# Four more full-height TensorE products per unit in the indexer's score stage of a hybrid decoder step

## The chip, the cores and the metric

The kernel runs on one core of one Trainium2 chip. The metric is the device time of one execution in microseconds (us), lower is better. The time before is the median of three runs, and one further execution was taken with the hardware profiler.

## What is computed

One inference step of a two-layer decoder for a prompt of 512 tokens and a group of 8 samples with a past of 1024 tokens each; model width 1024, 16 heads of 64, all in float32. Layer 0 uses indexer-sparse attention, layer 1 forgetting attention; each is followed by a gated MLP with a convolution. The change lies in layer 0, where an indexer scores every key for every query before attention and keeps the best:

```python
def dsa_attend(q, iq, iw, qpos, k, v, ik, kpos, n_sel):
    dots = jnp.einsum('bqhd,bsd->bqhs', iq.astype(f32), ik.astype(f32))
    score = jnp.einsum('bqhs,bqh->bqs', jax.nn.relu(dots), iw.astype(f32))
    causal = kpos[None, :] <= qpos[:, None]
    score = jnp.where(causal[None], score, -jnp.inf)
    top_score, idx = lax.top_k(score, n_sel)
    ...
```

There are 8 indexer heads of width 64 (`NIH`, `HD`), so a product of an indexer query with the indexer keys contracts over 64 rows.

## The kernel before, in words

Each engine has its own program, and semaphores tie them together. The step is a row of stages, and most end in a barrier of all engines (`phase_end`): inputs and the first part of the adaLN matrices, the projections of layer 0 ("head"), the indexer's scores, top-k, attention over the prompt, attention over the samples, output projection, MLP, and the same for layer 1 without the indexer.

The large projections (L494, and L1016 for the queries inside attention) split each float32 number into a high and a low part of type fp32r and sum three products of parts. `wH` holds the high part of the weights, 128 rows; ACT writes it (L472). The trace shows one matmul and one weight load for such a product, and two of each for a product of plain float32.

The score stage on TensorE is `pe_score`. It goes over 24 units, 3 query tiles (`qt` 1 to 3) by 8 heads. A unit's product (L834) takes 64 rows of `iqT` as the stationary part and moves 256, 384 or 512 columns of `ikT`, by query tile, into one of the banks 0 to 3 in turn. ACT applies relu (L870) and VectorE multiplies by the head's weight and accumulates (L905, L907); from the fifth unit on a product waits for the relu of four units earlier (`sc_relu`).

Between the units the same loop does the samples' share: in every third unit `turn(b)` transposes one sample's indexer keys from the cache with four 128 by 128 products (L817, bank 4), and in the next unit `dots(b - 1)` multiplies the sample before with two products of 64 rows and 512 columns (L824, banks 6 and 7). ACT copies the transposed keys (L862), POOL gathers the caches' pages into two slots of the ring (L410) as `turn` frees them and masks the queries (L891). The stage opens and closes with products of zeros (L828, L842) and ends with the samples' weighted score (L851), which VectorE copies (L921). Bank 5 isn't used in this stage.

Then VectorE runs top-k (L932, L933), 48 rounds, while TensorE multiplies 18 panels of the adaLN matrices (L518, L526). After a barrier attention begins: ACT splits the query weights into `wH` (L472), and each of the four head groups runs 16 units with a product of 68 rows (L1042), transposes (L1051), products with V (L1060) and, in three of the four groups, a part of the next group's query projection (L1016) put between by a list written out by hand (`QPARTS`). The samples' attention follows with transposes (L1276) and products with narrow stationary tiles (L1289).

Of the kernel before, what the change touches and what calls it, by code (L numbers as in the profile page):

```python
# [23 lines left out]
P = 128  # L24
# [28 lines left out]
PC = 256  # L53
# [131 lines left out]
def build(nc, I, O):  # L185
    with ExitStack() as ctx:
        def sb(name, shape, dt=F32):
            return ctx.enter_context(nc.sbuf_tensor(name, shape, dt))[tuple(slice(0, n) for n in shape)]
# [3 lines left out]
        def S(name):  # L192
            if name not in sems:
                sems[name] = ctx.enter_context(nc.semaphore(name))
            return sems[name]

        ps = ctx.enter_context(nc.psum_tensor("ps", [P, 8, 512], F32))
# [24 lines left out]
        wH = sb("wH", [P, 2, HK, PC], F32R)  # L222
# [111 lines left out]
        def panel_ready(pe, sec, i, j):  # L334
            s, _, full = fill(sec, i, j)
            pe.wait_ge(S(full_name(sec, s)), full)
            return s

        def panel_used(ins, s):
            ins.then_inc(S(f"ring_free{s}"), 1)  # L340
# [16 lines left out]
        class Chain:  # L357

            n = 0
# [448 lines left out]
                pool.wait_ge(S(f"{tag}_cp"), upto(copied, l, t))  # L808


        def pe_score(pe):

            def turn(b):
                s = panel_ready(pe, "kidx", b // 2, b % 2)
                pe.wait_ge(S("sk_evac"), 1 + b * 2)
                for n in range(NPG // 2):
                    ins = pe.transpose(ps[:, 4, n * P:n * P + P], ring[:, s, 2 * n * HD:2 * n * HD + P], ident)  # L817
                panel_used(ins, s)

            def dots(b):  # L820
                pe.wait_ge(S("sk_qz"), b + 1)
                pe.wait_ge(S("sk_evac"), 1 + b * 2 + 2)
                for c in range(2):
                    ins = pe.matmul(ps[:, 6 + c, :], iqz[0:HD, b % 2, :], ikb[0:HD, c * 512:c * 512 + 512], start=False, stop=False)  # L824
                ins.then_inc(S("sk_dots"), 1)

            for c in range(2):
                pe.matmul(ps[:, 6 + c, :], zeros[0:HD, :], const[0:HD, 0:512], start=True, stop=False)  # L828

            for u in range(3 * NIH):  # L830
                qt, h = u // NIH + 1, u % NIH
                if u >= 4:
                    pe.wait_ge(S("sc_relu"), u - 3)
                pe.matmul(ps[:, u % 4, 0:(qt + 1) * P], iqT[0:HD, h, qt * P:qt * P + P], ikT[0:HD, 0:(qt + 1) * P],  # L834
                          start=True, stop=True).then_inc(S("sc_dot"), 1)
                if u % 3 == 1:
                    turn(u // 3)
                if u % 3 == 2 and u >= 3:
                    dots(u // 3 - 1)
            dots(NS - 1)  # L840
            for c in range(2):
                pe.matmul(ps[:, 6 + c, :], zeros[0:HD, :], const[0:HD, 0:512], start=False, stop=True)  # L842
            pe.wait_ge(S("sc_relu"), 3 * NIH)
            pe.matmul(ps[0:64, 3, 0:NS], iqall[0:HD, 0:64], ikT[0:HD, SEQ:TOK], start=True, stop=True).then_inc(S("sk_all"), 1)

            pe.wait_ge(S("sk_iwx"), 1)
            pe.transpose(ps[0:64, 2, 0:NS], iwx[0:NS, :], ident[0:NS, 0:NS]).then_inc(S("sk_iwt"), 1)
            pe.wait_ge(S("sk_rs"), 3)
            pe.wait_ge(S("sk_iwbd"), 1)
            for c in range(2):  # L850
                pe.matmul(ps[0:NS, c, :], iwbd[0:64, :], Rsb[:, c * 512:c * 512 + 512], start=True, stop=True)  # L851
            pe.matmul(ps[0:NS, 2, 16:17], iwbd[0:64, :], Rsb[:, PAST:PAST + 1], start=True, stop=True).then_inc(S("sk_score"), 1)
# [818 lines left out]
        def _(pe):  # L1671
# [27 lines left out]
            for l in range(DEPTH):  # L1699
                if l == 1:  # L1700
                    pe.wait_ge(S("rms_rt"), 3)
                    pe.wait_ge(S("dn0_free"), 4 + KC)
                pe_head(pe, l)
                phase_end(pe, "pe")
                if l == 0:
                    pe_score(pe)
                    phase_end(pe, "pe")
                    pe_ada(pe, "ada0b", NSC, 8)
                else:
                    pe_logf(pe)  # L1710
                phase_end(pe, "pe")
                pe_attn(pe, l)
                phase_end(pe, "pe")
                pe_samp(pe, l)
                phase_end(pe, "pe")
                pe_out(pe, l)
                pe_rms(pe, 2 * l + 1, range(HK, KC))
                pe_up(pe, l)
                pe_down(pe, l)
                pe_rms(pe, 2 * l + 2, range(HK, KC))  # L1720
# [271 lines left out]
```

## Time and profile before

| | |
|---|---|
| median of 3 runs | 1977.87 us (1970.17 to 1978.65) |
| the profiled execution's own time | 1972.86 us |
| its span, first to last instruction | 1970.7 us |
| TensorE busy with matmuls | 1738.1 us, 88% |
| VectorE, ACT, POOL busy | 814.9, 677.3, 148.8 us |
| mean granted TensorE clock | 0.865 of 2.4 GHz |

Times in rows are us from the start of the span unless ns is said. A row of the trace tells the engine (PE is TensorE's matmuls, PEld its weight loads, DVE is VectorE), the line of the kernel, the operation, what it writes and reads, and how often. `64*128 64x256` is a matmul with 64 rows and 128 stationary columns that moves 64 by 256 elements. The granted clock (PEclk) is 1.00 at 2.4 GHz and 0.50 at 1.2 GHz. The time of one matmul overlaps that of the next, so the distance of their starts tells their pace.

### The profile page before, as it was taken

Reading aid. Unit: us, or ns where it says so; the run is one execution under the profiler, and the core shown is the slowest. Engines: PE = TensorE matmul, PEld = TensorE weight load, DVE = VectorE, ACT = ScalarE, POOL = GpSimd, SP = SyncE. Lnnn points to the kernel's source line nnn. Section 1 sums busy time; section 2 is a strip of 40 time slices with the busy share of each in tenths; the row PEclk is TensorE's granted clock in tenths of the full one; section 3 lists DMA queues with packets and bytes.
Section 4 is the critical chain, followed back from the end, with each engine's and each line's share of the span. In section 5 each row is a group of like instructions: output and inputs, shape, how many; then the busy total and the mean of one; then the engine's idle time right before and its main releaser. Section 6 shows DMA issues by size and latency. Waiting matters only on the chain.

```text
span 1970.7 us, 30885 instructions
## 1 busy us (share of the span) xinstructions
PE 1738.1 (88%) x12110; PEld 1491.1 (76%) x12110; DVE 814.9 (41%) x1752; ACT 677.3 (34%) x1212; POOL 148.8 (8%) x294
## 2 busy tenths in 40 slices
PE   4699996888997899999999786889969899999996
PEld 3584356777646799999899775777639899998996
DVE  1232295767532533333334522444232534433443
ACT  3422222433221433333433432444222533334333
POOL 0312001110010100000000021110110100000000
PEclk9695557878588899999999887997779899999998
DMA  6511292001046145444414011101263122322111
GB/s 172 178 58 42 74 300 86 22 0 43 1 171 214 57 158 164 151 150 154 158 44 131 16 55 64 43 0 43 93 228 107 65 86 86 106 75 90 58 61 44
DMA packets 154360, 189.52 MB, mean 96 GB/s; under 512 B 6789, under 2 KB 148269, under 8 KB 149974
## 3 DMA queue, kind: packets, MB, share of 16 engines
q1 hardware_dynamic: 143906, 144.65, 22.9%
q0 software_dynamic: 5600, 36.24, 5.1%
q10 hardware_dynamic: 4768, 7.42, 1.2%
q8 instruction: 61, 1.00, 0.2%
q14 instruction: 25, 0.20, 0.0%
HBM read 183.65 MB, written 4.83 MB: 96 GB/s over the span
## 4 chain that ended last, share of the span: by engine, by line
PE 74%; DVE 10%; issue 7%; ACT 4%; DMA 3%; ACTq 0%; DVEq 0%; POOL 0%; SPq 0%; POOLq 0%
PE ps L494 48%; PE ps L1060 3%; PE ps L1016 3%; PE ps L1042 2%; PE ps L1276 2%; PE ps L834 2%; PE ps L1289 2%; DVE arena L933 2%; PE ps L1318 1%; PE ps L824 1%; DVE small L932 1%; PE ps L518 1%; PE ps L1051 1%; PE ps L577 1%; DVE arena L1217 1%
## 5 line engine op out<-in xcount | busy, mean ns | idle before, releaser
L494 PE MATMUL ps<-hH,wH 128*128 128x260 f32 x2592 | 533.5, 287 | 59.5 <-DVE hL L645 39.0
L494 PE MATMUL ps<-hH,wL 128*128 128x260 f32 x2592 | 528.3, 286 | 0.0
L494 PE MATMUL ps<-hL,wH 128*128 128x260 f32 x2592 | 527.8, 286 | 0.0
L494 PEld LDWEIGHTS ps<-hH,wH 128*128 128x128 f32 x2592 | 406.8, 192 | 67.3 <-issue 65.0
L478 DVE TENSOR_TENSOR wL<-ring,wH 128x1024 fp32r<-128x1024 f32 (+1 forms) x172 | 203.6, 1188 | 557.6 <-ACT wH L472 557.5
L494 PEld LDWEIGHTS ps<-hH,wL 128*128 128x128 f32 x2592 | 406.0, 191 | 0.0
L494 PEld LDWEIGHTS ps<-hL,wH 128*128 128x128 f32 x2592 | 405.7, 191 | 0.0
L472 ACT ACTIVATE wH<-ring 128x1024 fp32r<-128x1024 f32 (+1 forms) x184 | 188.8, 1029 | 585.7 <-PE ps L494 572.9
L1124 ACT ACTIVATE arena<-arena 128x128 f32<-128x128 f32 (+3 forms) x128 | 72.1, 563 | 209.3 <-DVE arena L1203 118.9
L1042 PE MATMUL ps<-arena 68*128 (+4 forms) x256 | 119.6, 563 | 8.8 <-DVE arena L1199 3.0
L1060 PE MATMUL ps<-arena 128*128 (+1 forms) x640 | 109.5, 315 | 15.6 <-ACT arena L1132 15.0
L1060 PEld LDWEIGHTS ps<-arena 128*128 128x128 f32 x640 | 103.6, 236 | 25.5 <-ACT arena L1132 13.8
L1016 PE MATMUL ps<-hH,wH 128*128 128x260 f32 x256 | 65.4, 342 | 31.6 <-DVE wL L478 22.2
L1051 PEld LDWEIGHTS ps<-const,arena 128*128 128x128 f32 x320 | 51.4, 171 | 48.7 <-issue 32.7
L1051 PE MATMUL ps<-const,arena 128*128 128x128 f32 x320 | 70.6, 326 | 3.9 <-ACT arena L1124 3.6
L518 PE MATMUL ps<-ring,cT 128*32 128x256 f32 x768 | 67.7, 498 | 5.3 <-DMA ring<-in_w_ada 2.3
L1016 PEld LDWEIGHTS ps<-hH,wH 128*128 128x128 f32 x256 | 46.9, 226 | 32.9 <-issue 22.3
L1042 PEld LDWEIGHTS ps<-arena 68*128 68x128 f32 x256 | 50.2, 243 | 13.4 <-issue 7.3
L1624 DVE TENSOR_TENSOR hL<-arena,hH 128x2080 fp32r<-128x2080 f32 (+1 forms) x24 | 51.4, 2142 | 19.5 <-ACT hH L1619 19.5
L1132 ACT ACTIVATE arena<-ps 128x128 f32<-128x128 f32 (+3 forms) x128 | 53.8, 421 | 14.1 <-PE ps L1051 13.6
L1016 PE MATMUL ps<-hH,wL 128*128 128x260 f32 x256 | 58.2, 314 | 0.0
L1016 PE MATMUL ps<-hL,wH 128*128 128x260 f32 x256 | 58.2, 313 | 0.0
(255 smaller groups left out, 1880.7 us busy)
## 6 DMA issues: line engine op xcount, KB each, us to landing
ring<-in_w_ada SPq DMA_DIRECT2D x48, 1024.0 KB, 8.6
ring<-in_w_up SPq DMA_DIRECT2D x44, 1024.0 KB, 5.1
ring<-in_w_down SPq DMA_DIRECT2D x16, 1024.0 KB, 5.0
ring<-in_w_in_a SPq DMA_DIRECT2D x8, 1024.0 KB, 6.8
ring<-in_w_down SPq DMA_DIRECT2D x8, 768.0 KB, 4.3
ring<-in_w_in_b SPq DMA_DIRECT2D x6, 1024.0 KB, 5.9
ring<-in_w_o_a SPq DMA_DIRECT2D x4, 1024.0 KB, 7.7
ring<-in_w_o_b SPq DMA_DIRECT2D x4, 1024.0 KB, 8.1
```

What stands on the lines that cost most here:

```text
L472: act.activation(wH[:, h, 0:nk, 0:cols], panel_view(s)[:, HK * h:HK * h + nk, 0:cols], ACT.Copy).then_inc(S("w_hi"), 1)
L478: eng.tensor_tensor(wL[:, h, 0:nk, 0:cols], panel_view(s)[:, HK * h:HK * h + nk, 0:cols], wH[:, h, 0:nk, 0:cols].bitcast(F32), ALU.subtrac ...
L494: ins = pe.matmul(ps[:, 2 * p + half, 0:HT], w[:, h, kc, t * P:t * P + P], mov[:, k0 + kc, half * HT:half * HT + HT], start=(first and kc ...
L518: ins = pe.matmul(ps[q:q + 32, bank, 0:PC], cT[:, kc, :], panel_view(s)[:, kc, :], start=(kc < 4), stop=(kc >= 4))
L834: pe.matmul(ps[:, u % 4, 0:(qt + 1) * P], iqT[0:HD, h, qt * P:qt * P + P], ikT[0:HD, 0:(qt + 1) * P], start=True, stop=True).then_inc(S("s ...
L1016: ins = pe.matmul(ps[:, 2 * QPAIR + half, 0:HT], w[:, h, kc, t * P:t * P + P], mov[:, HK * h + kc, half * HT:half * HT + HT], start=(h + k ...
L1042: pe.matmul(ps[:, u % 2, 0:w], qst[0:K, hh, qt * P:qt * P + P], kaug[0:K, ds(g, 1), 0:w].rearrange("p o t -> p (o t)"), start=True, stop=T ...
L1051: ins = pe.transpose(ps[:, 2 + v % 2, kb * P:kb * P + P], Pr[:, v % 2, kb * P:kb * P + P], ident)
L1060: ins = pe.matmul(ps[:, 4, hh * HD:hh * HD + HD], PT[:, v % 2, kb * P:kb * P + P], Vt[:, kb, ds(g * HD, HD)], start=(kb == 0), stop=(kb == ...
L1124: act.activation(Pr[:, u % 2, 0:w], Sm[:, u % 2, 0:w], ACT.Exp, bias=nm[:, u:u + 1], accum_out=lsum[:, u:u + 1]).then_inc(S("at_p"), 1)
L1132: act.activation(PT[:, v % 2, 0:w], ps[:, 2 + v % 2, 0:w], ACT.Copy).then_inc(S("at_pt"), 1)
L1624: dve.tensor_tensor(hL[:, HK * h:HK * h + nk, :], gT[:, g0:g0 + nk, :], hH[:, HK * h:HK * h + nk, :].bitcast(F32), ALU.subtract)\
```

## The change

A helper `pe_busy` issues n products without a wait and without a semaphore. It is called with n = 4 and bank 5 after each unit's score product, before `turn` and `dots`. The operands are the part of `wH` that the projections left there: 128 rows, 128 stationary columns, 256 moving columns (`PC`), type fp32r. Nothing reads bank 5 in this stage.

```diff
+        def pe_busy(pe, bank, n):
+
+            for _ in range(n):
+                pe.matmul(ps[:, bank, 0:PC], wH[:, 0, 0, 0:P], wH[:, 0, 1, :], start=True, stop=True)
+
         def pe_score(pe):
...
                 pe.matmul(ps[:, u % 4, 0:(qt + 1) * P], iqT[0:HD, h, qt * P:qt * P + P], ikT[0:HD, 0:(qt + 1) * P],
                           start=True, stop=True).then_inc(S("sc_dot"), 1)
+                pe_busy(pe, 5, 4)
                 if u % 3 == 1:
                     turn(u // 3)
                 if u % 3 == 2 and u >= 3:
```

## Rows read from the trace of the kernel before

**Rows 1.** The page: busy time by engine, and the granted clock in 40 slices.

```profile
PE 1738.1 (88%) x12110; PEld 1491.1 (76%) x12110; DVE 814.9 (41%) x1752; ACT 677.3 (34%) x1212; POOL 148.8 (8%) x294
...
PEclk9695557878588899999999887997779899999998
```

**Rows 2.** Stretches: start:end, length, busy of PE, PEld, DVE, ACT, POOL, PEclk, DMA.

```profile
155.00:240.00 85.00, 80.28 (x129) 34.39 (x129) 17.65 (x33) 23.15 (x43) 10.61 (x18) 0.50 0.16 50
...
240.00:290.00 50.00, 49.45 (x354) 26.43 (x355) 46.96 (x127) 13.61 (x50) 0.00 (x0) 0.50 0.95 304
...
401.90:408.70 6.80, 6.73 (x23) 5.39 (x24) 3.07 (x10) 1.08 (x3) 0.00 (x0) 0.50 0.00 0
408.70:412.00 3.30, 3.30 (x16) 3.22 (x15) 2.24 (x8) 1.08 (x3) 0.00 (x0) 0.50 0.00 0
412.00:420.00 8.00, 8.00 (x55) 6.41 (x55) 4.80 (x17) 2.39 (x6) 0.00 (x0) 0.99 0.00 0
490.00:530.00 40.00, 39.40 (x136) 29.96 (x136) 26.40 (x94) 14.02 (x41) 0.00 (x0) 0.50 0.05 23
```

**Rows 3.** The chain that ended last, 154 to 246 us: start, length, what.

```profile
154.96 3.75 PE ps L828 x4
...
169.93 1.71 PE ps L834 x4
...
224.77 0.61 ACT arena L862
...
229.26 3.41 PE ps L842 x4
...
235.08 3.58 PE ps L851 x4
...
238.73 1.21 DVE arena L921
```

**Rows 4.** The waits of 155 to 241 us: who for whom, total, times, longest.

```profile
ACT arena L870 <- PE ps L834: 37.4, 17, 14.1
```

**Rows 5.** TensorE in order of time in the score stage: start, length, what.

```profile
158.51 1.91 PE L834 MATMUL ps<-arena 64*128 64x256 f32 x4
160.35 1.11 PE L817 MATMUL ps<-const,ring 128*128 128x128 f32 x4
161.39 2.93 PE L834 MATMUL ps<-arena 64*128 64x256 f32 x6
...
165.30 1.22 PE L834 MATMUL ps<-arena 64*128 64x256 f32 x2
166.31 3.62 PE L824 MATMUL ps<-arena 64*128 64x512 f32 x4
```

**Rows 6.** The chain, 400 to 414 us, in a head group of attention.

```profile
401.97 1.67 PE ps L1016 x6
...
404.92 0.64 PE ps L1051 x3
405.56 0.75 PE ps L1060 x4
406.30 1.41 PE ps L1016 x6
407.71 1.28 PE ps L1042 x2
```

**Rows 7.** TensorE in order of time at the start of attention.

```profile
305.08 0.64 PE L1016 MATMUL ps<-hH,wL 128*128 128x260 f32 x2
305.51 0.64 PE L1016 MATMUL ps<-hH,wH 128*128 128x260 f32 x2
...
311.24 0.41 PE L1016 MATMUL ps<-hL,wH 128*128 128x260 f32 x2
311.48 0.40 PE L1016 MATMUL ps<-hH,wL 128*128 128x260 f32 x2
```

**Rows 8.** All engines in order of time, 289 to 304 us, after top-k.

```profile
301.52 2.00 ACT L472 ACTIVATE wH<-ring 128x1024 fp32r<-128x1024 f32 x2 [9.60 <-DVEq L383]
```

## The prediction

> **What bounds the kernel now.** I read the page first, then the stretches with their granted clock, then the chain and the waits of the score stage. The page says that TensorE is busy for 88% of the span and that its granted clock is low in some slices, half in the fourth to sixth of 40 [rows 1]. The stretches put a stage to that [rows 2]: from 155 to 240 us, the score stage, TensorE is busy for 80.28 of 85 us and its clock is 0.50, that is 1.2 GHz, all the way. It is not idle and yet slow. The chain of waits runs through TensorE there from 154.96 us on [rows 3]: the opening product of zeros, the score products (L834), the transposes (L817) and the dot products (L824), with one break of about 1.4 us at the end (the ACT copy at 224.77). Then come the closing product, the score of the samples (L851, 3.58 us) and the copy on VectorE, after which top-k begins. The other engines wait for TensorE: ACT 37.4 us for L834 alone [rows 4]. So what TensorE gains or loses here reaches the end. Behind the stage stands top-k on VectorE; the weight split for attention starts only when it is over, at 301.52 [rows 8]. It begins with the last copy of the score stage and so moves with it, as does all that follows. TensorE's ada panels run beside it and move too; they aren't the last to end there.
>
> **The change, part by part.** It removes and moves nothing. It adds 4 products to each of 24 units, 96 in all, each with 128 rows, 128 stationary columns and 256 moving columns of fp32r, and 96 weight loads with them. They have no wait and no semaphore, write bank 5, which nobody reads in this stage, and read wH, which ACT writes again only at 301.52, beyond the barrier. So no engine waits for them by name. But they stand in TensorE's order behind the score product, and behind them stand the transposes, the dot products and the next score product: with TensorE on the chain, every microsecond of theirs is on the path. ACT's relu of the same unit is released before them and isn't delayed.
>
> *The products.* The nearest row is L1016, the same kind with 260 columns. At the low clock two of them start 0.43 us apart from the next two, 305.08 and 305.51 [rows 7], 0.215 us each, so 0.212 for 256 columns. 96 x 0.212 = 20.4 us. At the high clock the starts 311.24 and 311.48 give 0.12 each, 96 x 0.12 = 11.5 us.
>
> *Going from 64 rows to 128 and back.* The score and dot products use 64 rows of the array, the added ones 128. The stage does this already, round each group of transposes [rows 5]. Four score instructions of 256 columns take 1.71 us with nothing between [rows 3], but 1.84 from 158.51 to the transposes at 160.35: 0.13 us. Four transposes take 1.04 us up to 161.39, where L1051's take 0.64 for three [rows 6], or 0.85 for four: 0.19. The two score instructions behind transposes take 1.01 (165.30 to 166.31) in place of 0.85: 0.16. Together 0.48 us for one visit. In 8 units the products stand ahead of transposes and share a visit that is there already; in 16 the visit is new: 16 x 0.48 = 7.7 us. The first load of a new kind of product shows as 1.41 us for six L1016 where their stream is 1.29 [rows 6], 0.12 us; for 24 I take 0.1 each, 2.4 us. Bounds: nothing, because 68 rows beside 128 (L1042 behind L1016 at 407.71) leave no gap in the chain [rows 6], and 24 x 0.6 = 14.4 us, if no visit is shared. I take 10.1, because the 64-row transitions of this very stage are the nearer rows.
>
> The Trainium skill (TensorE: Matmul & The Clock Gate, section "Step-by-step: what each phase is for") says that weight loads are pulled ahead of running products when row groups don't conflict or the spare weight buffer takes them; by that the visits would be free and the sum 20.4 us. Rows 6 agree with it, rows 5 do not, and rows 5 are this stage.
>
> *The clock.* This decides the sign. It is not busy time that the stage lacks. Three stretches show what the engine did while the clock stayed low [rows 2]: the score stage with 64 rows; the ada panels, 128 rows with narrow stationary tiles and small products between, 49.45 of 50 us busy; and the last head group of attention, 490 to 530, where 68-row products alternate with 128-row ones and L1016 is absent. In the groups with L1016 the clock does rise, so full-height products can do it. But how densely must be read where it fails and where it works. From 401.9 to 408.7 there are twelve L1016 (1.67 + 1.41 us in the chain), three L1051 and four L1060 beside two pairs of L1042 of 1.28 us [rows 6]; full-height work fills about 4.5 of some 7 us, and the clock is 0.50 throughout [rows 2]. From 408.7 to 412.0 TensorE does transposes, L1060 and L1016 with no 68-row product between them, and only then does it go to 2.4 GHz (0.99 over the next 8 us) [rows 2].
>
> Now the changed stage at the low clock, in its densest part (first query tile): products 0.85, score 0.85, products 0.85, transposes 0.85, score 0.85, products 0.85, with about 1 us of transitions. That is 3.4 us of full height in about 6.1, thinner than the stretch that stayed low, and then 3.41 us of dot products with 64 rows follow. The longest piece without a 64-row product is products and transposes, 1.7 us, against 3.3 us in the stretch that worked. The second and third query tiles have score products of 1.28 and 1.71 us and are thinner still. I take it that the clock stays at 0.50.
>
> The Trainium skill (same page, section "What's actually happening") says that the engine is throttled by default and that activity releases it. Read as busy time, it would have the score stage at full clock already, the change without use, and the sum 11.5 us; rows 2 show 80.28 us busy at 0.50 and disagree.
>
> **Sum**: 20.4 + 10.1, about 30 us. The profiled execution took 1972.86 us (span 1970.7), which gives 2003; the median of the runs shown is 1977.87, 5 us above it, which gives 2008. I forecast 2005. Its own range: 1970.2 + 20.4 (lowest run, free transitions) = 1991, to 1978.65 + 35 (all transitions new and dearer) = 2014.
>
> **Rivals.**
> *The clock rises in the first query tile and holds* (the other sign). Place: a run of products, score, products, transposes early in the stage; from the point where that piece lifts the clock, everything there halves. Price: from 158.5 to 232.7 TensorE has about 72.7 us of work, which becomes 36.4; the products cost 11.5, the visits 16 x 0.24 = 3.8 (half the cold price), first loads 1.2, and L851 gives back 1.8. That is 72.7 - 36.4 - 16.5 + 1.8 = 21.6 us gained; some 10 us at the low clock ahead of the rise take 5 to 8 of that back (three or four units' products at 1.2 GHz, and work of that time that isn't halved), so 14 to 17 remain: 1956 from the profiled execution to 1964 from the median. Nothing else stops it: ACT has 23.15 us and VectorE 17.65 us of work in the 85 [rows 2], and POOL's gathers follow the transposes. For it: the density is close to that of the stretch at 402, which did rise 3 us later. Against it: it has to come in one of three rounds, and the rounds are thinner than what worked.
> *It rises late, or rises and falls again over the dot products*: part of the loss comes back, 1975 to 1990.
> *The transitions are free*: still slower, 1993 to 1998, inside the forecast's range.
> *The change does not do what it says*: if the products ran in time that TensorE has free, nothing would change, 1978; but it has 5 us free in 85, and those lie at the end.
>
> **How the numbers follow.** Forecast (with free transitions) 0.75, rise early 0.17, rise late or in part 0.07, no effect 0.01. The single number is the forecast's, 2005. To leave out 2 in 10 at most the range takes in the late rise and ends below at 1972; above at 2014. The likeliest case alone has 1991 to 2014. About 0.5%, some 10 us, is what a measurement of this kernel can tell from no change. Slower by more than that: the forecast and a part of the late rises, 0.76. Faster: the early rise, 0.17. Within: 0.07.
>
> **What would show it.** Right: PEclk 0.50 over the whole score stage, which grows from 85 to about 115 us; 96 products with starts 0.21 us apart; 0.1 to 0.2 us more at each change of height; top-k, still some 61 us (240 to 301), beginning about 30 us later. Wrong: any stretch of that stage with PEclk 1.00, above all from the first query tile on, and score products of 512 columns at half their length; the stage would then be about 70 us. If the clock stays low and the stage grows by 20 us only, the transitions were mis-sized.

## The result, and the profile of the changed kernel

| | before | changed |
|---|---|---|
| median of 6 runs each | 1976.51 us (1970.17 to 1979.61) | 2004.42 us (1999.84 to 2008.1) |
| ratio, 95% interval | | 1.0142 (1.0121 to 1.0164): 1.4% slower |
| the profiled execution's own time, and its span | 1972.86, 1970.7 us | 2005.68, 2003.5 us |
| score stage: first zeros to the first MAX8 of top-k | 154.96 to 240.39, 85.4 us | 156.95 to 273.19, 116.2 us |
| from that MAX8 to the end of the span | 1730.3 us | 1730.3 us |

The helper's lines move the numbering. In the changed kernel L814 is the added product, L839 the score product (L834 before), L822 the transposes (L817), L829 the dot products (L824), L833 and L848 the zeros (L828, L842), L857 the samples' score (L851), L868 and L876 ACT's copy of the keys and its relu (L862, L870). In the kernels of the experiments the lines behind L829 can stand one or two further down.

The spans differ by 32.8 us. The stage grew by 30.8; the other 2.0 lie ahead of it, where the profiled execution of the changed kernel came to the stage 2.0 us later (nothing is changed there; in the experiments that change nothing ahead of the stage it begins between 157.6 and 158.5). Behind the stage nothing was gained or lost.

The page, TensorE's busy time and the granted clock in 40 slices of 50 us, against [rows 1]:

```profile
PE 1770.1 (88%) x12206; PEld 1511.9 (75%) x12206; DVE 814.9 (41%) x1752; ACT 676.9 (34%) x1212; POOL 148.8 (7%) x294
...
PEclk9695555877677989999989987898689899999998
```

There are 96 matmuls more, and the low slices reach from the fourth to the seventh. The stretches of the stage and of the start of top-k, with columns as in [rows 2]:

```profile
157.00:190.00 33.00, 33.00 (x77) 18.82 (x78) 4.76 (x11) 5.84 (x13) 5.01 (x8) 0.50 0.11 32
190.00:230.00 40.00, 40.00 (x81) 19.74 (x80) 6.14 (x10) 8.72 (x16) 5.04 (x8) 0.50 0.09 27
230.00:273.00 43.00, 38.12 (x73) 15.66 (x72) 6.74 (x12) 8.65 (x15) 0.58 (x2) 0.50 0.15 49
273.00:280.00 7.00, 7.00 (x55) 3.71 (x56) 6.50 (x22) 1.58 (x5) 0.00 (x0) 0.50 0.56 178
```

The column behind the engines, PEclk, is what decides: 0.50 in every stretch. TensorE is busy without a gap for 73 us at 1.2 GHz, as before.

The chain that ended last, at the start of the stage (start, length, what):

```profile
161.55 1.15 PE ps L814 x4
162.70 1.15 PE ps L839 x2
163.85 1.15 PE ps L814 x4
165.00 0.85 PE ps L822 x4
```

The added products stand on the path themselves. TensorE in order of time, the first units (start, length, what):

```profile
160.49 1.06 PE L839 MATMUL ps<-arena 64*128 64x256 f32 x2
161.48 1.22 PE L814 MATMUL ps<-wH 128*128 128x256 f32 x4
162.63 1.22 PE L839 MATMUL ps<-arena 64*128 64x256 f32 x2
163.78 1.22 PE L814 MATMUL ps<-wH 128*128 128x256 f32 x4
164.80 1.05 PE L822 MATMUL ps<-const,ring 128*128 128x128 f32 x4
165.78 1.22 PE L839 MATMUL ps<-arena 64*128 64x256 f32 x2
166.93 1.22 PE L814 MATMUL ps<-wH 128*128 128x256 f32 x4
```

Read the distances of the starts. A score product of 256 columns streams for 0.85 us (1.71 for two, [rows 3]), and four products for 4 x 0.213 = 0.85. From 160.49 to 161.48 the score product takes 0.99, that is 0.14 more; the products from 161.48 to 162.63 take 1.15, 0.30 more; the next score product stands between two visits and takes 1.15, of which 0.14 is its own change to full height and 0.16 the change back. One visit to 128 rows thus costs 0.14 + 0.30 + 0.16 = 0.60 us besides the stream. Where transposes follow, they share the visit: 1.02 for the products (163.78 to 164.80) and 0.98 for the transposes, which took 1.04 before [rows 5], so only 0.17 - 0.06 = 0.11 us more.

The sum of these: 96 x 0.213 = 20.5, 16 x 0.60 = 9.6, 8 x 0.11 = 0.9; together 31.0 where the stage grew by 30.8.

The waits of the stage (who for whom, total, times, longest), against [rows 4]:

```profile
ACT arena L876 <- PE ps L839: 58.0, 20, 14.1
...
PEld ps L814 <- issue: 25.8, 24, 1.5
```

ACT's wait for the score product grew from 37.4 to 58.0 us. Nobody waits for L814 by name; the 25.8 us ahead of its loads are marked issue, idle time of the load part of TensorE in which it waits for nothing that the profile shows.

### The profile page after: what moved, and what is told of

It is laid out like the page before. It is cut to its first block, busy times and chain, and to the rows that moved or that the text cites. A ratio compares the mean times of both kernels' runs of the same rounds, so it can differ in the third digit from the quotient of the medians.

```text
span 2003.5 us, 31077 instructions
## 1 busy us (share of the span) xinstructions
PE 1770.1 (88%) x12206; PEld 1511.9 (75%) x12206; DVE 814.9 (41%) x1752; ACT 676.9 (34%) x1212; POOL 148.8 (7%) x294
## 3 DMA queue, kind: packets, MB, share of 16 engines
q8 instruction: 62, 1.02, 0.2%
## 4 chain that ended last, share of the span: by engine, by line
PE 74%; DVE 10%; issue 7%; ACT 4%; DMA 3%; ACTq 0%; DVEq 0%; POOL 0%; SPq 0%; POOLq 0%
PE ps L494 47%; PE ps L1066 3%; PE ps L1022 3%; PE ps L1048 2%; PE ps L839 2%; PE ps L1282 2%; PE ps L1295 2%; DVE arena L939 2%; PE ps L829 1%; PE ps L1324 1%; PE ps L814 1%; DVE small L938 1%; PE ps L518 1%; PE ps L1057 1%; PE ps L577 1%
```

## The experiments

Beside the account above, by which the loss is stream plus changes of height at a clock that stays at 1.2 GHz (**theory A**: full-height work lifts the clock only in an unbroken run, longer than the change's, and 64-row work can then hold it), these rivals were tried: **B**, 64-row work gives a lifted clock back at once; **C**, the loss goes with the number of added products and not with the changes of height; **D**, no number of products per unit lifts the clock in this stage; **E**, the change's fours take a lifted clock away; **F**, it is the amount of full-height work that matters, not how it is grouped; **G**, 64-row work can't hold the clock for the length of this stage. All runs but e2, which halves the rows, keep `pe_busy` as in the change; only the calls differ, and the calls of the change are left out unless the diff shows one. Nobody reads what the added products write, and no kernel leaves out any of the computation.

The first batch's kernel before had a median of 1974.77 us (15 runs), the second's 1973.24 (7 runs), the last one's 1973.08 (11 runs).

| run | added products | median us (range) | ratio to before, 95% | stage us | clock in the stage |
|---|---|---|---|---|---|
| e1_burst | 24 at the end of the head | 1968.86 (1965.86 to 1973.67) | 0.9973 (0.996 to 0.9987) | 84.3 | 1.00 to 163.7, then 0.50 |
| e2_half | 4 per unit, 64 rows | 1992.85 (1989.94 to 1996.2) | 1.0104 (1.0078 to 1.0129) | 105.9 | 0.50 |
| e3_two | 2 per unit | 1996.37 (1989.27 to 1999.83) | 1.011 (1.0079 to 1.0142) | 106.0 | 0.50 |
| e4_twelve | 12 per unit | 1983.81 (1981.09 to 1990.15) | 1.0056 (1.0035 to 1.0078) | 95.6 | 1.00 from 166.1 to 241.2 |
| e5_bridge | 24 at the end of the head, 12 at unit 1 | 1946.6 (1946.16 to 1950.8) | 0.9871 (0.9851 to 0.9891) | 55.2 | 1.00 to 199.4 |
| e6_burst_four | 24 at the end of the head, 4 per unit | 1961.37 (1958.25 to 1962.28) | 0.9934 (0.9916 to 0.9952) | 70.2 | 1.00 to 213.7 |
| e7_grouped | 12 in each of 8 units | 1958.47 (1955.76 to 1960.51) | 0.992 (0.9902 to 0.9938) | 67.9 | 1.00 from 167.6 to 212.0 |
| e8_late_burst | 24 at unit 1 | 1947.8 (1944.87 to 1950.4) | 0.9873 (0.9852 to 0.9894) | 61.2 | 1.00 from 166.7 to 204.2 |
| e9_end_bridge | as e5, and 16 ahead of the last dots | 1943.67 (1940.93 to 1974.43) | 0.9872 (0.9823 to 0.9921) | 51.6 | 1.00 to 207.8 |

Behind the stage the profiled executions scatter by some us (from the first MAX8 to the end 1724.1 to 1733.7 us), so the stage is the sharper measure.

### The changes of height: e2_half and e3_two

```diff
 def pe_busy(pe, bank, n):
...
-        pe.matmul(ps[:, bank, 0:PC], wH[:, 0, 0, 0:P], wH[:, 0, 1, :], start=True, stop=True)
+        pe.matmul(ps[:, bank, 0:PC], wH[0:HD, 0, 0, 0:P], wH[0:HD, 0, 1, :], start=True, stop=True)
```

> The four products per unit with 64 rows in place of 128, so that the height never changes between score product, added products and dot products. Theory A with a price for each change of height (0.30 us each way): clock 0.50, the added products cost their stream only, 96 x 0.212 = 20.4 us, total about 1997 us. Theory C (a product costs its stream and an exposed weight load, whatever its height): the same as with full height, about 2006 us.

The same 96 products with 64 rows, in order of time:

```profile
161.46 1.06 PE L839 MATMUL ps<-arena 64*128 64x256 f32 x2
161.96 1.41 PE L814 MATMUL ps<-wH 64*128 64x256 f32 x4
163.17 1.05 PE L839 MATMUL ps<-arena 64*128 64x256 f32 x2
```

One score product and four products take 1.71 us from 161.46 to 163.17: twice 0.85, the stream and nothing else. The stage grew by 105.9 - 85.4 = 20.5, exactly 96 x 0.213. So the other 10.3 us of the change go with the 128 rows, not with the products, their bank or their operands. C falls. (The median lies below the 1997 expected; the four executions reach from 1990 to 1996, and the profiled one, of 1990, is also 6 us shorter behind the stage.)

```diff
-                pe_busy(pe, 5, 4)
+                pe_busy(pe, 5, 2)
```

> Two full-height products per unit in place of four. Theory A with a price for each change of height: 16 units x (0.43 + 0.30 + 0.30) + 8 units x (0.43 + 0.30 - 0.19) = 20.8 us, total about 1997 us, clock 0.50. Theory C: half of what four cost, 15 us, total about 1991 us.

```profile
162.14 0.80 PE L814 MATMUL ps<-wH 128*128 128x256 f32 x2
162.86 1.22 PE L839 MATMUL ps<-arena 64*128 64x256 f32 x2
164.01 0.79 PE L814 MATMUL ps<-wH 128*128 128x256 f32 x2
```

Two products take 0.72 us, 0.43 of stream and again 0.29; the score product after them takes 1.15 as in the change. Half the products save half the stream alone: 48 x 0.213 + 10.5 = 20.7, measured 106.0 - 85.4 = 20.6.

### Can the clock rise here at all: e4_twelve and e1_burst

```diff
-                pe_busy(pe, 5, 4)
+                pe_busy(pe, 5, 12)
```

> Twelve full-height products per unit. Theory A: the clock rises in the first query tile and holds; score stage about 93 us, total 1978 to 1992 us, so less than with four products although three times as many are added. Theory D (the clock cannot be lifted in this stage at all): 24 units with 2.55 us of products and the same changes of height, about 72 us more than before, total about 2048 us.

Two stretches of it, and its first units in order of time:

```profile
158.00:166.00 8.00, 8.00 (x20) 4.68 (x19) 0.36 (x1) 0.39 (x1) 2.87 (x5) 0.50 0.22 66
166.10:241.00 74.90, 73.44 (x384) 49.91 (x384) 15.62 (x26) 20.94 (x39) 7.57 (x12) 1.00 0.16 50
```

```profile
162.28 2.93 PE L814 MATMUL ps<-wH 128*128 128x256 f32 x12
165.13 1.15 PE L839 MATMUL ps<-arena 64*128 64x256 f32 x2
166.22 1.71 PE L814 MATMUL ps<-wH 128*128 128x256 f32 x12
```

After the first twelve the second twelve already run at twice the pace (1.71 us in place of 2.93), and the clock stays at 1.00 for 75 us, until 241.2, behind a wait for ACT (more of it with e9). Three times the work of the change makes the stage 20.6 us shorter than the change does. D falls. It is still 10.2 us longer than with no products, since 288 of them are paid.

```diff
                 pe_head(pe, l)
+                if l == 0:
+                    pe_busy(pe, 0, 24)
                 phase_end(pe, "pe")
```

> 24 full-height products in one piece at the end of the head stage, where TensorE idles about 3 us before the barrier, and none in the score units. Theory A (the clock is lifted by an unbroken run of full-height work, and the 64-row work, once it runs at 2.4 GHz, is busy enough to hold it there): PEclk 1.00 over the score stage from its first microseconds, the stage shrinks from 85 to about 50 us, the total is 1938 to 1950 us. Theory B (64-row work, as the larger share of the time, pulls the clock down again): PEclk back at 0.50 within the first query tile, total 1970 to 1985 us.

Theory A missed here: 1968.86, not 1938 to 1950. In order of time, and its stretches:

```profile
154.31 4.35 PE L814 MATMUL ps<-wH 128*128 128x256 f32 x24
158.89 1.95 PE L833 MATMUL ps<-const,zeros 64*128 64x512 f32 x4 [0.23 <-issue]
160.68 1.02 PE L839 MATMUL ps<-arena 64*128 64x256 f32 x4
163.36 0.85 PE L822 MATMUL ps<-const,ring 128*128 128x128 f32 x4 [1.65 <-DMA ring<-in_cache_kidx_a,idx]
```

```profile
157.00:163.00 6.00, 4.47 (x22) 2.87 (x21) 1.12 (x3) 0.73 (x2) 3.98 (x8) 1.00 0.20 48
164.00:243.00 79.00, 74.11 (x122) 31.36 (x125) 16.65 (x31) 22.34 (x41) 7.56 (x12) 0.50 0.15 47
```

The 24 products lift the clock, and zeros and score products run at twice their pace (1.95 us in place of 3.75). But now TensorE comes to the first transposes before the first gather of indexer keys has landed, stands idle for 1.65 us, and the clock is back at 0.50. At 1.2 GHz this gather was covered. The run leaves two readings: the wait took the clock, or 64-row work did (B). The Trainium skill (TensorE: Matmul & The Clock Gate, section "HAM oscillation — how this bites in real kernels") tells of a kernel whose clock falls back while it waits for transfers between groups of products; that speaks for the first, which the next runs test.

### Was it the wait: e5_bridge and e8_late_burst

```diff
+                if u == 1:
+                    pe_busy(pe, 5, 12)
                 if u % 3 == 1:
                     turn(u // 3)
...
                 pe_head(pe, l)
+                if l == 0:
+                    pe_busy(pe, 0, 24)
```

> The 24 products at the end of the head stage as in the first experiment, and one group of 12 in bank 5 ahead of the first transposes, where that kernel's TensorE stood idle for the first gather; no others. Theory A, mended (the clock fell there because TensorE waited 1.6 us for the gather, not because the work has 64 rows): PEclk 1.00 to the end of the score stage, which takes 48 to 53 us, total 1936 to 1950 us. Theory B (64-row work cannot hold the clock): PEclk 0.50 again within some 10 us of the bridge, total 1960 to 1972 us.

Twelve products fill the time in which TensorE had waited. Stretches, and the end of the stage in order of time:

```profile
157.50:199.00 41.50, 37.97 (x125) 19.28 (x126) 16.08 (x28) 20.42 (x40) 10.81 (x18) 1.00 0.33 102
200.00:212.60 12.60, 9.18 (x19) 2.58 (x21) 1.61 (x6) 2.00 (x3) 0.00 (x0) 0.50 0.00 0
```

```profile
195.24 1.88 PE L829 MATMUL ps<-arena 64*128 64x512 f32 x4
198.58 2.95 PE L829 MATMUL ps<-arena 64*128 64x512 f32 x4 [1.46 <-ACT arena L869]
201.32 3.62 PE L849 MATMUL ps<-const,zeros 64*128 64x512 f32 x4
```

From the bridge on the clock holds through all three query tiles, over score and dot products of 64 rows and transposes alone: B falls. That speaks for the wait as what e1 lost the clock by, though the twelve products that fill it are full-height work too. The stage is 55.2 us, above the 48 to 53 expected, for two reasons that the trace shows: four rounds now wait for ACT's copy of the keys (0.80, 0.59, 0.17 and 0.46 us), and after a wait of 1.46 us for the same copy the clock falls, so that the last dot products, the zeros (3.62 us) and the samples' score run slowly.

```diff
+                if u == 1:
+                    pe_busy(pe, 5, 24)
                 if u % 3 == 1:
                     turn(u // 3)
```

> 24 products in one piece ahead of the first transposes, at the low clock, and no others anywhere. Theory A: they cost 5.1 us at most and lift the clock for the rest of the stage, total 1942 to 1955 us. Theory B: the clock falls again, total 1972 to 1980 us.

```profile
163.40 4.58 PE L814 MATMUL ps<-wH 128*128 128x256 f32 x24
167.81 0.60 PE L822 MATMUL ps<-const,ring 128*128 128x128 f32 x4
```

```profile
158.00:166.00 8.00, 7.99 (x20) 5.09 (x21) 1.05 (x3) 0.77 (x2) 3.07 (x6) 0.50 0.24 66
167.00:200.00 33.00, 30.98 (x107) 15.84 (x105) 12.30 (x22) 17.64 (x35) 7.68 (x12) 1.00 0.27 80
```

A quarter of the change's products, in one piece at one place, makes the kernel 1.3% faster than before: the first part of the stage and the piece itself run at 1.2 GHz until 166.7, the rest at 2.4.

### Grouping or amount: e6_burst_four and e7_grouped

```diff
+                pe_busy(pe, 5, 4)
                 if u % 3 == 1:
                     turn(u // 3)
...
                 pe_head(pe, l)
+                if l == 0:
+                    pe_busy(pe, 0, 24)
```

> The 24 products at the end of the head stage, and the change's own four per unit behind them. Theory A (the 96 products are a loss because they run, and leave the stage, at 1.2 GHz; with the clock already up the same 96 cost about 24 x 0.47 us of stream and 16 x 0.41 us of changes of height): clock 1.00, stage 64 to 68 us, total 1952 to 1962 us, faster than before. Theory E (the four per unit hinder in themselves, whatever the clock): no faster than before, 1975 us or more.

This is the changed kernel with the clock lifted ahead of it.

```profile
158.00:213.00 55.00, 53.94 (x208) 29.08 (x208) 16.20 (x28) 20.88 (x40) 10.62 (x18) 1.00 0.25 77
214.00:228.00 14.00, 10.66 (x17) 3.05 (x15) 1.53 (x5) 1.99 (x3) 0.00 (x0) 0.50 0.01 1
```

The stage takes 70.2 us in place of 116.2 (64 to 68 were expected, with the clock up to its end), and the whole 1961.37. The fours don't take the clock away (E falls); they delay TensorE enough to cover the first gather, as the twelve of e5 did. They are no help otherwise: without them e5 is 15 us faster.

```diff
+                if u % 3 == 1:
+                    pe_busy(pe, 5, 12)
                 if u % 3 == 1:
                     turn(u // 3)
```

> The change's 96 products, but 12 in one piece ahead of each group of transposes in place of 4 in every unit. Theory A (an unbroken piece of full height is what lifts the clock: 12 products and the transposes make 3.4 us): the clock rises in one of the first rounds and holds, total 1950 to 1968 us. Theory F (only the number of products in the stage counts, not how they lie): clock 0.50 as with the change; 96 x 0.212 and no new change of height give about 20 us more, total about 1994 us.

The same 96 products, but twelve ahead of each group of transposes, so that all share a visit:

```profile
163.87 2.93 PE L814 MATMUL ps<-wH 128*128 128x256 f32 x12
166.59 1.05 PE L822 MATMUL ps<-const,ring 128*128 128x128 f32 x4
167.58 1.57 PE L839 MATMUL ps<-arena 64*128 64x256 f32 x6
```

From 163.87 to 167.58, 3.7 us, TensorE does full-height work alone, and then the score products run at 2.4 GHz. The amount is that of the change, the median 1958.47 in place of 2004.42. F falls: how the products are grouped decides. How long a group has to be isn't shown by these runs.

### Holding the clock to the end: e9_end_bridge

```diff
+            pe_busy(pe, 5, 16)
             dots(NS - 1)
```

This stands beside the two calls of e5.

> The 24 products at the end of the head and the 12 ahead of the first transposes, as in the run before, and 16 more (bank 5) ahead of the last dot products, where TensorE waited 1.46 us for ACT's copy of the last sample's keys and the clock then fell at 199.4. If the fall came from that wait alone (theory A, mended): the clock stays 1.00 through the last dot products and the closing zeros; the products cost 16 x 0.12 = 1.9 us, of which 1.5 replaces the wait; last dot products 1.9 in place of 3.4 and zeros 1.8 in place of 3.4; the stage is 2.5 to 3 us shorter than the 55.2 of the run before (52 to 53), and if the clock also holds until the samples' score, 1.7 less again (50 to 51). Median 1941 to 1945. If the clock falls there for another reason (theory G: 64-row work alone can't hold 2.4 GHz for longer than some 40 us): it falls at the same place or soon after, and the stage is 56 to 57.

```profile
198.19 2.17 PE L814 MATMUL ps<-wH 128*128 128x256 f32 x16
200.29 1.98 PE L829 MATMUL ps<-arena 64*128 64x512 f32 x4
202.11 1.88 PE L850 MATMUL ps<-const,zeros 64*128 64x512 f32 x4
...
206.29 2.12 PE L859 MATMUL ps<-arena 64*8 64x512 f32 x4 [1.98 <-ACT arena L887]
```

With the wait filled the clock stays up until 207.8, behind the next wait: dot products 1.98 in place of 2.95 us, zeros 1.88 in place of 3.62, the samples' score 2.12 in place of 3.58. But the 16 products are full-height work as well as a filling, so this run alone doesn't say which of the two kept the clock up. Three others do, in which full-height work stands among the rest all the way; their last dot products, in e4, e6 and e7:

```profile
239.83 2.42 PE L829 MATMUL ps<-arena 64*128 64x512 f32 x4 [1.46 <-ACT arena L868]
213.56 3.63 PE L829 MATMUL ps<-arena 64*128 64x512 f32 x4 [1.46 <-ACT arena L868]
211.74 3.50 PE L829 MATMUL ps<-arena 64*128 64x512 f32 x4 [1.46 <-ACT arena L869]
```

There too the clock falls behind this wait (at 241.2, 213.7 and 212.0), though full-height work ended only 2.0 to 2.8 us before the wait began; in e5 64-row work alone ran for 4.5 us from one group of transposes to the next (184.13 to 188.62), and the clock held. So G, by which the length of 64-row work is the cause, falls. In all seven runs whose clock was up in this stage it fell between 0.2 us before and 1.5 us behind the end of a wait of 1.46 us or more, and at no shorter one. The stage is 51.6 us, 3.6 less than e5's. Over the whole kernel this can't be told from e5 (0.9872 beside 0.9871): the profiled execution came to the stage 1.1 us later and took 2.1 us more behind it. Two of its six executions took 1969.93 and 1974.43 us, the level of the kernel before; they left no trace, but their mean granted clock, 0.874 and 0.873, lies near that of the kernel before (0.866 to 0.871) and below that of the other four (0.887 to 0.891). So they ran much of the time without the gain in clock; where they lost it stays open.

## Why the prediction was right

**TensorE is the path, and every microsecond of the products counts**: right. 30.8 us of stage became 30.8 us of span, and 27.9 between the medians. Top-k is still 61.1 us (first MAX8 273.19, the weight split 334.32) and all behind it moved along.

**The products, 20.4 us**: right; e2, which has the stream alone, measures 20.5.

**The visits, 10.1 us**: right in sum (10.5 in the trace), and e2 and e3 show that it is a price per visit. That the sum came so close is partly luck. The 2.4 us for the first load of a new kind of product were put under the wrong head: in e2 the products are as new a kind, and nothing shows (1.71 us for 0.85 + 0.85). The share put on one change was a little off: the step that took 0.19 us for the products' own place from the transposes and 0.1 for a first load is 0.30 in one piece, so "0.1 to 0.2 us more at each change of height" holds for the two score products beside it (0.14 and 0.16) and not for the products. The bound from below, no cost at all because 68 rows beside 128 leave no gap [rows 6], does not carry over to 64 rows. The rule of the Trainium skill (TensorE: Matmul & The Clock Gate, section "Step-by-step: what each phase is for") that loads are pulled ahead would give 20.4 us, as the prediction reads it; the stage grew by 30.8, so the trace disagrees with that here. In the change the first added product and its load both start at 161.48, when the score product is all but over (160.49 + 1.06), and the load part was idle for 0.65 us before; in e2 they start at 161.96 and 161.89, about half a us before its end (161.46 + 1.06). That the load is what takes the time was not tried.

**The clock stays at 0.50**: right, and the reason, that full-height work is too scattered, holds: e7 joins the same products to pieces of 3.7 us and the clock rises after the first; e8 rises inside its only piece. But the measure that the prediction took for it, the longest piece without a 64-row product (1.7 us, against the 3.3 us that had worked in attention), isn't shown to be the right one. Its own rows hold a piece of 2.8 us, L1051, L1060 and L1016 from 404.92 to 407.71 [rows 6], at which the clock didn't rise. And in the first head group of the same trace (a piece of the chain, then a stretch with columns as in [rows 2]) it did rise close behind a 68-row pair:

```profile
355.25 1.28 PE ps L1042 x2
355.00:360.00 5.00, 5.00 (x27) 3.95 (x26) 2.24 (x8) 1.09 (x3) 0.00 (x0) 0.75 0.00 0
```

A mean of 0.75 over 5 us, with the clock low at their start, puts the rise halfway, near 357.5, about 1 us behind the end of L1042. In e4 it came at 166.1, 1.0 us into the 64-row product behind the first twelve. So a piece without a break isn't the whole rule, and theory A goes too far where it says "only"; that grouping decides is shown, by what measure stays open.

**The rival "the clock rises in the first query tile and holds"** did not come, but its price was sound: it gave 1956 to 1964, and e6, where the clock is up for the fours, measures 1961.37. (The agreement is partly luck: in e6 the clock is up from the start, where the rival paid for some 10 us at 1.2 GHz, and is lost from 213.7 on, where the rival held it.) So the forecast's sign hung on the clock alone, as it said. What the rival lacked are the waits that a faster TensorE uncovers: the first gather (1.65 us in e1) and ACT's copy (1.46 us in e5), at which the clock fell again.

**The single number**: 2005 beside 2004.42. The sum gave 2003 from the profiled execution, which took 2005.68 with the 2.0 us ahead of the stage. The stage's 30.8 us against the 27.9 between the medians show how far one execution's sum can be trusted here: to some 3 us. That 2005 came within 1 us is luck.

## What to carry to other kernels

A busy engine at half clock is not helped by more work as such: the same 96 products made this stage 30.8 us longer when they were spread out and 17.5 us shorter in groups of twelve. Four full-height products between 64-row ones cost their stream and 0.60 us a visit; 24 in one piece cost 4.4 us once and halve what follows, so put such products together, next to full-height work that is there already. Then look for the first wait that the faster engine uncovers, since the clock fell at waits of about 1.5 us here, and put the next piece into that wait. Whether a filling of 64 rows would do as well was not tried, and two of six executions of e9 missed the gain.

## What was not expected of the hardware

- Work of 64 rows, which ran 85 us at 1.2 GHz without lifting the clock, holds 2.4 GHz once it is lifted: 41.5 us in e5, through waits of 0.80 us and less, with nothing at full height but the twelve products and eight short groups of transposes. At waits of 1.46 us (e4 to e8), 1.65 us (e1) and 1.98 us (e9) it fell. Not every such wait does it: in the head stage of the kernel before one of 1.62 us (145.32 to 146.94) passed at 1.00, and the clock fell at the next, also of 1.62 us (148.06 to 149.68).
- More added work can be cheaper: twelve products per unit gave a stage of 95.6 us, four gave 116.2, two 106.0.
- Between 64 and 128 rows each visit cost 0.60 us at 1.2 GHz, and about 0.4 at 2.4 GHz (in e6 four products take 0.67 us, where four products of e8 at that clock take 4 x 0.12, and the score product behind them 0.62 in place of 0.43); between 64-row products of different lines and operands nothing shows (e2). Which part of the engine needs this time was not tried.
